# A quarter of the low-part subtraction on POOL in the last two stages of a streaming encoder step

### What does this kernel compute?

```python
def swiglu_ffn(x, w_gate, w_up, w_down):
    return (jax.nn.silu(x @ w_gate) * (x @ w_up)) @ w_down

def sgu_mixer(x, w_in, b_in, ln_g, ln_b, w_s, b_s, w_out):
    z = jax.nn.gelu(x @ w_in + b_in, approximate=False)
    u, v = jnp.split(z, 2, axis=-1)
    v = layer_norm(v, ln_g, ln_b)
    w = jnp.tril(w_s[:, :L, :L])
    vg = v.reshape(B, N, L, SGU_GROUPS, SGU_GROUP_DIM)
    mixed = jnp.einsum('gts,bnsgc->bntgc', w, vg) + b_s[:, :L].T[:, :, None]
    y = (u * mixed.reshape(B, T, SGU_HALF)) @ w_out
    return y, v

def block(x, s0, i):                      # one layer
    h = swiglu_ffn(rms_norm(x, norm_pre[i, 0]), ...)
    x = x + 0.5 * rms_norm(h, norm_post[i, 0])
    h, st = gla_mixer(...) if i % 2 == 0 else sgu_mixer(...)
    x = x + rms_norm(h, norm_post[i, 1])
    h = swiglu_ffn(rms_norm(x, norm_pre[i, 2]), ...)
    x = x + 0.5 * rms_norm(h, norm_post[i, 2])
    return x, st
```

### Which lines change?

In the SGU stage and the last FFN stage (all of their blocks but the first four of each stage and the last two of the stream, 74 in all) VectorE subtracts only columns 0 to 1535 of a block. POOL subtracts columns 1536 to 2047 into the same buffer, in the order of the blocks, as soon as ScalarE's high part is there, and counts up a semaphore of its own. TensorE waits for both. Around POOL's reciprocal root of the layer norm and its stores of `v` the blocks are taken in groups, each up to the block that is split by then.

```diff
+    SHARED = list(range(chunk0[4] + AHEAD + 1, chunk0[5])) + list(range(chunk0[5] + AHEAD + 1, COUNT - 2))
+    SHARE = CHUNK - BANK
...
-        w_hi, w_lo, w_used = sem("w_hi"), sem("w_lo"), sem("w_used")
+        w_hi, w_lo, w_lo_rest, w_used = sem("w_hi"), sem("w_lo"), sem("w_lo_rest"), sem("w_used")
...
                 dve.wait_ge(w_hi, split_at(n))
-                dve.tensor_tensor(wlo[slot_of[n]][:, 0:width(n)], raw[slot_of[n]][:, 0:width(n)],
-                                  whi[:, n % NHI, 0:width(n)].bitcast(F32), ALU.subtract).then_inc(w_lo, 1)
+                size = SHARE if n in SHARED else width(n)
+                dve.tensor_tensor(wlo[slot_of[n]][:, 0:size], raw[slot_of[n]][:, 0:size],
+                                  whi[:, n % NHI, 0:size].bitcast(F32), ALU.subtract).then_inc(w_lo, 1)
...
+            def split_rest(blocks):
+
+                for n in blocks:
+                    pool.wait_ge(w_hi, split_at(n))
+                    pool.tensor_tensor(wlo[slot_of[n]][:, SHARE:CHUNK], raw[slot_of[n]][:, SHARE:CHUNK],
+                                       whi[:, n % NHI, SHARE:CHUNK].bitcast(F32), ALU.subtract).then_inc(w_lo_rest, 1)
...
                 if kind == "sgu":
+                    statistics_at = chunk_at(b, ("v", VB - 1, 1)) + AHEAD
+                    stored_at = chunk_at(b, ("u", VB - 1, 1)) + AHEAD
+                    split_rest(n for n in SHARED if n <= statistics_at)
                     pool.wait_ge(ln_eps, 1)
                     pool.tensor_tensor(ln_rstd[:, :], ln_var[:, :], minus_half[:, 0:1], ALU.pow).then_inc(ln_pow, 1)
+                    split_rest(n for n in SHARED if statistics_at < n <= stored_at)
                     pool.wait_ge(ln_done, VB)
...
+                    split_rest(n for n in SHARED if stored_at < n < chunk0[b + 1])
+                if b == LAST - 1:
+                    split_rest(n for n in SHARED if n >= chunk0[b])
             boundary(LAST)
...
                     if (what, c) != ("down", FC - 1) and not very_first:
                         pe.wait_ge(w_lo, split_at(n))
+                    if n in SHARED:
+                        pe.wait_ge(w_lo_rest, SHARED.index(n) + 1)
...
                     pe.wait_ge(w_lo, split_at(n))
+                    if n in SHARED:
+                        pe.wait_ge(w_lo_rest, SHARED.index(n) + 1)
```

### Where does the old version spend its time?

One profiled execution on the slowest core, in us unless ns is written; L12 is line 12 of the kernel. 1 busy time (PEld: TensorE's weight loads), 2 busy tenths in 40 slices (PEclk: granted clock), 3 DMA queues, 4 the chain that ended last, 5 costly groups with the idle time before them and its releaser, 6 DMA issues. The chain is left out here.

```text
span 936.2 us, 11302 instructions; the slowest of 8 cores (924.8 to 936.2 us)
## 1 busy us (share of the span) xinstructions
PE 875.1 (93%) x4586; PEld 725.5 (77%) x4586; DVE 684.2 (73%) x506; ACT 577.2 (62%) x493; POOL 28.9 (3%) x48
## 2 busy tenths in 40 slices
PE   4999999999999999799999899999789997999876
PEld 4999999999988776588888688888677775776655
DVE  4664454544457477688888798888698998999876
ACT  3644443333445675577777677777587776977663
POOL 2000000000001012100000000000000000000000
PEclk8999999999999999799999999999989999999999
DMA  7999955543454884999999999999999999999991
GB/s 203 338 330 338 296 212 191 198 180 139 180 188 169 220 275 155 280 292 337 337 337 328 340 338 339 333 335 342 333 334 335 338 329 331 339 337 337 333 338 33
DMA packets 39027, 263.74 MB, mean 282 GB/s; under 512 B 4640, under 2 KB 4912, under 8 KB 8096
## 3 DMA queue, kind: packets, MB, share of 16 engines
q1 hardware_dynamic: 37312, 257.34, 82.3%
q0 software_dynamic: 1664, 5.69, 2.4%
HBM read 261.30 MB, written 1.70 MB: 281 GB/s over the span
## 5 line engine op out<-in xcount | busy, mean ns | idle before, releaser
L691 DVE TENSOR_TENSOR wlo_sb<-raw_sb,whi_sb 128x2048 fp32r<-128x2048 f32 x242 | 548.1, 2280 | 180.8 <-ACT whi_sb L410 179.8
L410 ACT ACTIVATE whi_sb<-raw_sb 128x2048 fp32r<-128x2048 f32 x242 | 458.1, 1907 | 192.4 <-PE bank L1115 94.8
L1113 PE MATMUL bank<-whi_sb,xhi_sb 128*128 128x512 f32 x360 | 145.1, 403 | 2.1 <-DVE xlo_sb L739 2.1
L1114 PE MATMUL bank<-wlo_sb,xhi_sb 128*128 128x512 f32 x360 | 143.1, 398 | 0.0
L1115 PE MATMUL bank<-whi_sb,xlo_sb 128*128 128x512 f32 x360 | 142.8, 397 | 0.0
L1207 PE MATMUL bank<-xhi_sb,whi_sb 128*128 128x256 f32 x480 | 133.9, 279 | 0.8 <-DVE wlo_sb L691 0.8
L1209 PE MATMUL bank<-xhi_sb,wlo_sb 128*128 128x256 f32 x480 | 133.8, 279 | 0.0
L1208 PE MATMUL bank<-xlo_sb,whi_sb 128*128 128x256 f32 x480 | 133.7, 279 | 0.0
L1207 PEld LDWEIGHTS bank<-xhi_sb,whi_sb 128*128 128x128 f32 x480 | 90.0, 188 | 1.3 <-DVE wlo_sb L691 1.0
L1208 PEld LDWEIGHTS bank<-xlo_sb,whi_sb 128*128 128x128 f32 x480 | 90.0, 188 | 0.3
L1209 PEld LDWEIGHTS bank<-xhi_sb,wlo_sb 128*128 128x128 f32 x480 | 90.1, 188 | 0.0
(11 more groups left out here) (219 smaller groups left out, 937.0 us busy)
## 6 DMA issues: line engine op xcount, KB each, us to landing
raw_sb<-weights SPq DMA_DIRECT2D x241, 1024.0 KB, 22.0
raw_sb<-weights SPq DMA_DIRECT2D x12, 256.0 KB, 17.7
z_sb<-norm_post POOLq DMA_DIRECT2D x4, 512.0 KB, 14.0
x_sb<-x SPq DMA_DIRECT2D x2, 512.0 KB, 6.1
first_states_sb<-state POOLq DMA_DIRECT2D x1, 512.0 KB, 7.1
last_states_sb<-state POOLq DMA_DIRECT2D x1, 512.0 KB, 8.3
state_out<-first_states_sb POOLq DMA_DIRECT2D x2, 256.0 KB, 16.5
state_out<-last_states_sb POOLq DMA_DIRECT2D x2, 256.0 KB, 19.5
```

Of the source, the lines that this page charges most:

```text
L410: act.activation(whi[:, n % NHI, 0:width(n)], raw[slot_of[n]][:, 0:width(n)], ACT.Copy).then_inc(w_hi, 1)
L691: dve.tensor_tensor(wlo[slot_of[n]][:, 0:width(n)], raw[slot_of[n]][:, 0:width(n)], whi[:, n % NHI, 0:width(n)].bitcast(F32), ALU.subtract ...
L1113: pe.matmul(out, hi, w[0], start=start, stop=False)
L1114: pe.matmul(out, hi, w[1], start=False, stop=False)
```

### What were the times without the change?

| | before |
|---|---|
| time, median of 3 runs | 929.42 us (928.93 to 932.73) |
| profiled execution: its time / span of its slowest core | 938.19 us / 936.2 us |
| spans of the 8 cores | 924.8 to 936.2 us |
| TensorE busy | 875.1 us (93%) |
| VectorE busy | 684.2 us (73%) |
| ScalarE busy | 577.2 us (62%) |
| POOL busy | 28.9 us (3%) |
| subtraction of the low part (VectorE, L691) | 242 instructions, 548.1 us, 2280 ns each |
| rounding to the high part (ScalarE, L410) | 242 instructions, 458.1 us, 1907 ns each |
| read from HBM | 261.30 MB, 281 GB/s over the span |

### Faster or slower?

The edit cost 2.2% of the run time.

The kernel takes 950.95 us (median of four executions) against 929.17 us before, measured beside it. The other three took 950.01 to 951.35 us, 950.55 in the median. The ratio of the means is 1.0222, with a 95% interval from 1.019 to 1.0255. The kernel is slower by 2.2%, and at least by 1.9%.

What follows compares the result with a forecast made beforehand. VectorE was to replace the DMA as the limit: 11 to 51 us more work over 74 blocks, less about 10 us of idle time, leaves 1 to 41, 21 in the middle, hence 950 us, range 928 to 970.

Steps and rivals of the forecast that it cites:

- That the DMA and VectorE limit the two stages together: Last two stages: DMA busy 0.99 to 1.00 of every stretch, VectorE 39.69 and 39.66 of 40 us in two.
- That VectorE waited for weights only near the end: Last two stages before the change: VectorE waits for weights only near the end, up to 1.7 us at a time.
- That POOL and VectorE exclude each other: Split blocks: POOL and VectorE cannot run side by side, since a tiny POOL operation took 2.54 us instead of 0.54.
- That it is only operations with two operands from SBUF: POOL beside VectorE: the engines exclude each other where both read two operands from SBUF.
- The hold: Each of 74 split blocks: POOL's subtraction holds VectorE 0.71 to 1.25 us, for 0.15 to 0.69 us more per block.
- The idle time that takes it up: VectorE's idle time outside the stage boundaries absorbs about 10 us of the added work (3.3 in 700 to 780, 6.7 in 860 to 900).

### Why was the prediction right, and where its terms were off?

**The main cause.** POOL's subtraction reads SBUF, and while it does, VectorE's subtraction can't run. Over the 74 blocks POOL held VectorE up by 63 us, to relieve it of 39 us, and VectorE replaced the DMA as the limit of the last two stages: from 820 to 900 us it is busy for 39.7 of every 40 us, ScalarE no longer waits for the DMA when it rounds a block (10.1 us before on core 4), and 929.17 us became 950.95. With a POOL subtraction beside every block that nobody waits for, the kernel before became 58 us slower; with POOL writing for 1.6 us per block without reading, and TensorE waiting for it, it became no slower (926.2 against 927.3 us). So it is the reading, and not the second engine that TensorE waits for.

Mean ns of one instruction in the last two stages on core 4, the slowest core in the profiled execution of the change; the last two columns are the kernel in which POOL only writes, and the one in which it reads and nobody waits for it:

| instruction of VectorE | kernel before | the change | POOL only writes | POOL reads, no handoff |
|---|---|---|---|---|
| weight subtraction, 2048 columns | 2286 | | | 2922 |
| weight subtraction, 1536 columns | | 2450 | 1756 | |
| `um` subtraction, two operands in SBUF | 419 | 1330 | 419 | 1144 |
| `h` low part, two operands in SBUF | 426 | 724 | 426 | 894 |
| `h` CAST, one operand in SBUF | 295 | 878 | 295 | 879 |
| product with an operand in PSUM (128x256) | 417 | 412 | 423 | 413 |

**That the DMA and VectorE limit the two stages together: right.** The prediction took the DMA as the limit before the change, with VectorE just under it. With that quarter subtracted by nobody and POOL idle, VectorE had 39 us less to do, the DMA stayed at 0.99 to 1.00 of every stretch, and the kernel gained 1.9 us (925.4 against 927.3; the executions span 923.4 to 927.3 and 925.8 to 928.4). So there was next to nothing to win by a faster VectorE, and much to lose by a slower one. That VectorE waited for weights only near the end was not so: three waits of 0.55 us stand between 705 and 718 us on the core that was read, 3.3 of 11.7 us in all before 870 us.

**That POOL and VectorE exclude each other: right, and read from one row.** Before the change a POOL operation on one element per partition had taken 2.54 us instead of 0.54 because it became ready while VectorE was in a weight subtraction. It ended 0.4 us after the first of VectorE's subtractions, which fits a wait for that one and then its own 0.54 us. The prediction took this as mutual. After the change both directions are on the timeline: POOL's subtraction, 1.30 us beside VectorE operations that read PSUM, took up to 2.9 us; and VectorE's `um` subtraction that came behind it took 1.50 instead of 0.42 us.

The Trainium skill ("SBUF — State Buffer", Who interferes with whom) says that a VectorE instruction with two SBUF inputs contends with a GpSimd instruction that reads SBUF, not with one that only writes it, and that the first to issue holds the port until it is done. The runs agree on each count: VectorE's whole-block subtraction took 2922 against 2286 ns where POOL read, the one of three quarters 1756 ns both beside POOL's memsets and with POOL idle, and on the timeline of the change the one that came second waited, in both directions.

**That it is only operations with two operands from SBUF: too narrow.** The CAST of `h` reads one operand, and it went from 295 to 878 ns in the change and to 879 ns where POOL only read constants. The same page of the Trainium skill says that copies and casts can enter a mode that uses both ports and then contend, when their operands meet its conditions. This CAST takes 295 ns for 256 columns where a subtraction of the same size takes 426, which fits such a mode but doesn't show it. Reading one operand from SBUF is not enough to be held up: VectorE's BATCH_NORM_STATS2, which reads only `v` from SBUF, took 681 ns after the change and 687 before, though five of its six ran beside a POOL subtraction (the one at 695.83 us beside POOL's at 696.11, which took its bare 1.30 us). Whether POOL's writes hold the CAST up is not shown: its 295 ns in the memset kernel come from CASTs of which none fell beside a memset. The CAST cost 4 us in all, so the sum hardly felt it.

**The hold: within its bounds, a little under the middle.** The prediction gave each POOL instruction 0.71 to 1.25 us of VectorE's time. Measured: 74 x (2450 - 1756) ns on the weights is 51.4 us, 6 x 911 ns on `um` 5.5, 7 x 583 ns on the CAST 4.1, 7 x 298 ns on `h` 2.1; 63.1 us, or 0.85 us for each POOL instruction. Less the relief, 74 x (2286 - 1756) ns = 39.2 us, VectorE has 23.9 us more to do (over the whole kernel the profiles of the slowest cores show it busy 23.1 us longer, 707.3 against 684.2); the middle of the prediction was 31.

**The idle time that takes it up: near its size, and the rest of the account stays open.** The prediction took off 10 us of VectorE's idle time, read from one core. On that core VectorE's wait for weights fell from 12.1 to 1.2 us, on core 4 only from 6.6 to 3.0, and in the mean of the eight cores from 9.75 to 1.94. So 23.9 us more work less 7.8 us of idle time makes 16 us. The traces agree with that within 2 us: from VectorE's `mean_x` ahead of the SGU stage to the end, the two stages took 255.9 us before and 269.9 after in the mean of the cores, 14.0 us more (17.9 on core 4). But the medians of the timed executions lie 21.4 us apart (929.17 and 950.55, without the one at 991.0). The profiled execution of before was itself 9 us slower than its median, and no trace shows where, so about 7 us of the difference are not accounted for.

The forecast added 21 us (31 less 10), the measured terms make 16, and the medians lie 21.4 apart. That 950 us stands within 1 us of the measured 950.95 is therefore in part luck.

### What carries over to other kernels?

Before work goes from VectorE to an idle POOL, ask whether POOL's part reads SBUF while VectorE has operations with two operands from SBUF: here the two took turns, and a POOL instruction cost VectorE most of its own length (0.85 of 1.3 us, for 0.53 us saved). POOL's memsets beside such operations cost nothing, and neither did POOL's reads beside VectorE operations that take one operand from PSUM. The loss shows on VectorE as longer instructions and not as waits, so compare the length of an instruction with its bare one. And a busy share of 99% is no proof of a limit: VectorE was busy for 39.7 of 40 us before the change, but the DMA stood at 99% as well, and it was the one that held the end until VectorE was made slower.

### What was not expected of the hardware?

A VectorE CAST with a single SBUF operand was held up by POOL's reads as well (295 to 878 ns), while BATCH_NORM_STATS2 with a single one (687 against 681 ns), a TENSOR_SCALAR from PSUM (746 against 741 ns) and a product of PSUM with SBUF (417 against 412 ns) felt nothing.
